# mLSTM heads of a two-block transformer: values product with tokens on partitions, denominators and norm as columns

**Trace summary.** One profiled execution on the slowest core, in us unless ns is written; L12 is line 12 of the kernel. 1 busy time (PEld: TensorE's weight loads), 2 busy tenths in 40 slices (PEclk: granted clock), 3 DMA queues, 4 the chain that ended last, 5 costly groups with the idle time before them and its releaser, 6 DMA issues.

```text
span 2340.6 us, 26933 instructions
## 1 busy us (share of the span) xinstructions
PE 2216.8 (95%) x10044; PEld 1780.8 (76%) x10044; DVE 1270.9 (54%) x1970; ACT 820.8 (35%) x1194; POOL 101.2 (4%) x79
## 2 busy tenths in 40 slices
PE   6999999999999999999999999998786999999998
PEld 6888888777666778778888878887554867888886
DVE  7886776764555443443333376656565454443443
ACT  4522222232323442242222254444453334332332
POOL 3000000100000000100000030000000101000001
PEclk9999999999999999999999999999897999999999
DMA  7654554422212223223323222112111312333332
GB/s 287 233 189 148 178 188 152 167 77 72 73 54 63 81 73 99 87 76 99 99 90 99 88 93 64 55 55 81 54 54 34 119 45 81 100 99 93 104 91 72
DMA packets 65108, 237.83 MB, mean 102 GB/s; under 512 B 7328, under 2 KB 7456, under 8 KB 64240
## 3 DMA queue, kind: packets, MB, share of 16 engines
q1 hardware_dynamic: 61344, 220.90, 29.0%
q0 software_dynamic: 2512, 13.47, 1.8%
q10 hardware_dynamic: 1152, 2.10, 0.2%
HBM read 232.21 MB, written 4.23 MB: 101 GB/s over the span
## 4 chain that ended last, share of the span: by engine, by line
PE 81%; DVE 11%; ACT 5%; issue 2%; DMA 1%; SPq 0%; DVEq 0%; ACTq 0%
PE bank L1777 22%; PE bank L1778 22%; PE bank L1779 22%; PE bank L2075 2%; PE bank L1814 2%; DVE work L1061 2%; PE bank L1816 2%; PE bank L1815 2%; PE bank L1952 1%; DVE wlo L1052 1%; PE bank L1977 1%; ACT work L694 1%; ACT whi L531 1%; DVE work L1227 1%; PE bank L2151 1%
## 5 line engine op out<-in xcount | busy, mean ns | idle before, releaser
L1777 PE MATMUL bank<-hhi,whi 128*128 128x512 f32 x1536 | 613.6, 399 | 5.8 <-DVE hlo L1098 3.1
L1052 DVE TENSOR_TENSOR wlo<-raw,whi 128x1024 fp32r<-128x1024 f32 (+1 forms) x353 | 430.7, 1220 | 324.5 <-ACT whi L531 322.1
L1779 PE MATMUL bank<-hhi,wlo 128*128 128x512 f32 x1536 | 601.1, 391 | 0.0
L1778 PE MATMUL bank<-hlo,whi 128*128 128x512 f32 x1536 | 601.1, 391 | 0.0
L531 ACT ACTIVATE whi<-raw 128x1024 fp32r<-128x1024 f32 (+1 forms) x353 | 368.0, 1043 | 475.7 <-PE bank L1779 411.2
L1777 PE MATMUL bank<-ghi,whi 128*128 128x512 f32 (+1 forms) x976 | 372.9, 382 | 18.2 <-DVE wlo L1052 14.7
L1778 PE MATMUL bank<-glo,whi 128*128 128x512 f32 (+1 forms) x976 | 368.8, 378 | 0.0
L1779 PE MATMUL bank<-ghi,wlo 128*128 128x512 f32 (+1 forms) x976 | 368.7, 378 | 0.0
L1777 PEld LDWEIGHTS bank<-hhi,whi 128*128 128x128 f32 x1536 | 290.2, 189 | 79.0 <-issue 12.6
L1779 PEld LDWEIGHTS bank<-hhi,wlo 128*128 128x128 f32 x1536 | 289.7, 189 | 61.6
L1778 PEld LDWEIGHTS bank<-hlo,whi 128*128 128x128 f32 x1536 | 290.2, 189 | 60.6 <-issue 2.9
(11 more groups left out here) (264 smaller groups left out, 2017.7 us busy)
## 6 DMA issues: line engine op xcount, KB each, us to landing
raw<-w SPq DMA_DIRECT2D x393, 512.0 KB, 3.6
work<-w SPq DMA_DIRECT2D x16, 512.0 KB, 7.2
raw<-w SPq DMA_DIRECT2D x16, 384.0 KB, 3.1
work<-rows_hbm POOLq DMA_DIRECT2D x8, 512.0 KB, 5.9
xT<-x_t POOLq DMA_DIRECT2D x1, 2048.0 KB, 10.8
kv_hbm<-work POOLq DMA_DIRECT2D x2, 1024.0 KB, 4.4
work<-kv_hbm POOLq DMA_DIRECT2D x2, 1024.0 KB, 6.0
y_t<-xT ACTq DMA_DIRECT2D x8, 256.0 KB, 2.2
```

The source lines that it names most:

```text
L1052: nc.vector.tensor_tensor(wlo[v % 2][:, 0:kc * P], raw[u % 4][:, 0:kc * P], whi[v % 2][:, 0:kc * P].bitcast(F32), ALU.subtract).then_inc(w ...
L1777: nc.tensor.matmul(dst, wh[:, ws], hi[:, c, :], start=c == 0, stop=False)
L1778: nc.tensor.matmul(dst, wh[:, ws], lo[:, c, :], start=False, stop=False)
L1779: ins = nc.tensor.matmul(dst, wl[:, ws], hi[:, c, :], start=False, stop=c == kc - 1)
```

**Old kernel.**

| | before |
|---|---|
| time, median of 3 | 2348.64 us (2343.47 to 2349.5) |
| profiled execution | 2342.4 us, span 2340.6 us |
| TensorE busy | 2216.8 us (95%) |
| VectorE busy | 1270.9 us (54%) |
| ScalarE busy | 820.8 us (35%) |
| mean granted TensorE clock | 0.98 of full |

**Reference program.**

```python
# mlstm_scan, one chunk
log_d = cum[..., :, None] - cum[..., None, :] + igc[..., None, :]
...
d_mat = jnp.exp(log_d - m_t[..., None])
scores = jnp.einsum('bhtd,bhsd->bhts', qc, kc) * d_mat
num = (jnp.einsum('bhts,bhse->bhte', scores, vc)
       + w_inter[..., None] * jnp.einsum('bhtd,bhde->bhte', qc, c_st))
den = jnp.sum(scores, axis=-1) + w_inter * jnp.einsum('bhtd,bhd->bht', qc, n_st)
h_out = num / jnp.maximum(jnp.abs(den), jnp.exp(-m_t))[..., None]
# token_mixer
h_m = mlstm_scan(forward) + flip_seq(mlstm_scan(backward))
mlstm_out = head_rmsnorm(from_heads(h_m), mlstm_g, MLSTM_HEADS) * jax.nn.sigmoid(m_o)
return jnp.concatenate([hgrn_out, mlstm_out], axis=-1) @ w_out
```

**Modification.** The values product is turned round: a 128x128 block of decayed scores is the stationary operand, and 128 values plus a column of ones move past it, so that numerators come out with tokens on partitions and the denominator as a 129th column. Denominators, their floors (turned into columns by 16 small matmuls, in place of a DMA broadcast) and the norm's sums are then columns. ScalarE scales the forward half, VectorE adds the backward half, ScalarE takes the norm, and TensorE transposes the result back. The convolution taps of the next head are cut into pieces and put earlier or between other work, and the orders of all three engines are changed to match. The diff, cut (of the orders only the first head's on VectorE is shown):

```diff
+        def token_out(dr, j, n):
+            at_ = (j % 2) * (P + 1)
+            return bank[((6, 7), (5, 3))[dr][j // 2]][:, at_:at_ + n]
...
-                for k in range(4):
-                    at_ = 32 * k + NB * (k % 2)
+                for k in range(2):
+                    at_ = 32 * k + NB * k
                     pool.dma_start(rows_hbm[k], gate_rows[at_:at_ + NB, :]).then_inc(rows_out, 16)
-                pool.wait_ge(rows_out, 64)
+                pool.wait_ge(rows_out, 32)
                 for h in range(NH2):
                     if h == 0:
                         pool.wait_ge(op_src, NH2 - 1)
                     else:
                         pool.wait_ge(s_exp, NB * h)
-                    pool.dma_start(neg_m, spread(0, h)).then_inc(neg_m_in, 16)
-                    if h == 0:
-                        pool.wait_ge(o2_done, NH2)
-                    else:
-                        pool.wait_ge(ml_step, ML_STEPS * h)
-                    pool.dma_start(em, spread(2, h)).then_inc(em_in, 16)
...
-            def magnitudes(h):
-                if h > 0:
-                    act.wait_ge(hnorm_t, NH2 + h)
-                for dr in range(2):
-                    act.wait_ge(nd_done, 2 * h + dr + 1)
-                    nc.scalar.activation(ml_h[dr], bank[(5, 3)[dr]][:], ACT.Abs).then_inc(abs_done, 1)
...
+            def forward(h):
+                act.wait_ge(den_step, 4 * h + 4)
+                if h > 0:
+                    act.wait_ge(tok_turned, h)
+                for j in range(NB):
+                    nc.scalar.activation(tok[:, j, :], token_out(0, j, P), ACT.Copy,
+                                         scale=den_col[:, j:j + 1]).then_inc(fwd_done, 1)
+            def token_norm(h):
+                for j in range(NB):
+                    act.wait_ge(both_done, NB * h + j + 1)
+                    ins = nc.scalar.activation(square[0][:, j * P:(j + 1) * P], tok[:, j, :], ACT.Square,
+                                               accum_out=square_col[:, j:j + 1])
+                ins.then_inc(tok_sq, 1)
+                act.wait_ge(tok_sq, h + 1)
+                nc.scalar.activation(square_col, square_col, ACT.Ln, bias=eps_col[:, 0:1],
+                                     scale=1.0 / P).then_inc(tok_root, 1)
+                act.wait_ge(tok_root, 2 * h + 1)
+                nc.scalar.activation(square_col, square_col, ACT.Exp, scale=-0.5).then_inc(tok_root, 1)
+                act.wait_ge(tok_root, 2 * h + 2)
+                for j in range(NB):
+                    ins = nc.scalar.activation(tok[:, j, :], tok[:, j, :], ACT.Copy, scale=square_col[:, j:j + 1])
+                ins.then_inc(tok_done, 1)
...
-                link(stt(gate_rows[64 + 32 * dr:72 + 32 * dr, :], R["t"], -1.0, R[f"cum{dr}"], ALU.mult, ALU.subtract))
+                link(stt(R[f"cum{dr}"], R["t"], -1.0, R[f"cum{dr}"], ALU.mult, ALU.subtract))
...
-                head_out(NH2 + h, ml_h[0], "mlstm_g", ml[h % 2]["o"])
+                dve.wait_ge(tok_turned, h + 1)
+                stt(opnd[h % 2][:], bank[4][:], vcol("mlstm_g", h), ml[h % 2]["o"], ALU.mult, ALU.mult).then_inc(op_src, 1)
...
-            def steps(h):
-                n = ML_STEPS * h
-                dve.wait_ge(em_in, 16 * (h + 1))
+            def denominators(h):
+                dve.wait_ge(nd_done, h + 1)
                 for dr in range(2):
-                    dve.wait_ge(abs_done, 2 * h + dr + 1)
-                    nc.vector.tensor_tensor(ml_h[dr], ml_h[dr], em[:, dr, :], ALU.max).then_inc(ml_step, 1)
-                    dve.wait_ge(ml_step, n + 3 * dr + 1)
-                    nc.vector.reciprocal(ml_h[dr], ml_h[dr]).then_inc(ml_step, 1)
-                    dve.wait_ge(ml_step, n + 3 * dr + 2)
-                    nc.vector.tensor_tensor(ml_h[dr], bank[6 + dr][:], ml_h[dr], ALU.mult).then_inc(ml_step, 1)
-                dve.wait_ge(ml_step, n + 6)
-                nc.vector.tensor_tensor(ml_h[0], ml_h[0], ml_h[1], ALU.add).then_inc(ml_step, 1)
+                    for i in range(2):
+                        at_ = NB * dr + 2 * i
+                        den = token_out(dr, 2 * i, 2 * P + 2).rearrange("p (j f) -> p j f", f=P + 1)[:, :, P:P + 1]
+                        ins = nc.vector.tensor_copy(den_col[:, at_:at_ + 2].unsqueeze(2), den)
+                ins.then_inc(den_step, 1)
+                if h == 0:
+                    dve.wait_ge(floor_done, 1)
+                dens, larger = (c.rearrange("p (d j) -> p d j", j=NB) for c in (den_col, den_max))
+                dve.wait_ge(den_step, 4 * h + 1)
+                stt(larger, dens, -1.0, view(floor_col[:, h:h + 1], [8 * NB + 4, 2], [8, NB]), ALU.mult,
+                    ALU.max).then_inc(den_step, 1)
+                dve.wait_ge(den_step, 4 * h + 2)
+                nc.vector.tensor_tensor(larger, larger, dens, ALU.max).then_inc(den_step, 1)
+                dve.wait_ge(den_step, 4 * h + 3)
+                nc.vector.reciprocal(den_col, den_max).then_inc(den_step, 1)
+            def both(h):
+                for j in range(NB):
+                    dve.wait_ge(fwd_done, NB * h + j + 1)
+                    stt(tok[:, j, :], token_out(1, j, P), den_col[:, NB + j:NB + j + 1], tok[:, j, :], ALU.mult,
+                        ALU.add).then_inc(both_done, 1)
...
             split_next(U + 5)
+            dve.wait_ge(o2_done, NH2)
+            taps(1, 0, 5)
+            hg_out(NH2 - 1)
             unit_evac(U + 5)
             decayed(0, 0)
             split_next(U + 6)
-            hg_out(NH2 - 1)
             operand_lo(J_Y2 + NH2 - 1, NH2 - 1)
             decayed(0, 1)
-            after_unit(U + 6)
-            taps(1, 0, 4)
+            taps(1, 5, 8)
             decayed(0, 2)
-            taps(1, 4, 10)
+            unit_evac(U + 6)
+            split_next(U + 7)
+            taps(1, 8, 10)
             masked_rows(1)
             decayed(0, 3)
-            after_unit(U + 7)
-            steps(0)
-            after_unit(U + 8)
+            unit_evac(U + 7)
+            denominators(0)
+            split_next(U + 8)
+            both(0)
...
+                    ins = nc.tensor.matmul(bank[7][:, at_:at_ + 8], row[f"cum{dr}"][0:8, b * P:(b + 1) * P],
+                                           ident[0:8, 0:8], start=True, stop=True)
+            ins.then_inc(floor_in, 1)
...
-            def num_den(h, b):
+            def values_over(h, b):
                 pe.wait_ge(s_done, NB * h + b + 1)
                 if b == 0:
                     pe.wait_ge(vtok_done, 2 + NH2 + h + 1)
                     if h > 0:
-                        pe.wait_ge(ml_step, ML_STEPS * h)
+                        pe.wait_ge(both_done, NB * h)
                     else:
                         pe.wait_ge(hnorm_t, NH2)
-                v = ml[h % 2]["v"][:, b * P:(b + 1) * P]
-                last = b == NB - 1
+                        pe.wait_ge(floor_done, 1)
+                first = ((0, 0), (0, 2), (0, 0), (2, 2))
+                final = ((1, 1), (3, 3), (3, 1), (3, 3))
                 for dr in range(2):
                     t0, t1, at_ = s_range(dr, b)
-                    for lhs, dst in ((v, bank[6 + dr]), (ones, bank[(5, 3)[dr]])):
-                        if dr == 1 and b > 0:
-                            nc.tensor.matmul(dst[:, 0:b * P], lhs, sT[h % 2][:, at_:at_ + b * P], start=False, stop=False)
-                        own = b * P - t0 if dr == 1 else 0
-                        ins = nc.tensor.matmul(dst[:, t0 + own:t1], lhs, sT[h % 2][:, at_ + own:at_ + t1 - t0], start=b == 0,
-                                               stop=last)
-                    if last:
-                        ins.then_inc(nd_done, 1)
+                    for j in range(t0 // P, t1 // P):
+                        i, d = 2 * dr + j // 2, at_ + j * P - t0
+                        ins = nc.tensor.matmul(token_out(dr, j, P + 1), sT[h % 2][:, d:d + P], ml[h % 2]["v"][:, b, :],
+                                               start=(b, j) == first[i], stop=(b, j) == final[i])
+                if b == NB - 1:
+                    ins.then_inc(nd_done, 1)
+            def turn_back(h):
+                pe.wait_ge(tok_done, h + 1)
+                if h < NH2 - 1:
+                    pe.wait_ge(vtok_done, 2 + NH2 + h + 2)
+                else:
+                    pe.wait_ge(op_src, NH2 + h)
+                for j in range(NB):
+                    ins = nc.tensor.transpose(bank[4][:, j * P:(j + 1) * P], tok[:, j, :], ident)
+                ins.then_inc(tok_turned, 1)
```

More of the change, by code:

```diff
@@ L40 @@
 EVENTS = 3 + LEVELS + 1
-ML_STEPS = 7
 MLP_PARTS = 4
@@ L199, in build @@
         scT = place(NB * (S + P))
-        ml = [{"q": place(S + 4), "k": place(S + 4), "v": place(S), "o": place(S)} for _ in range(2)]
+        ml = [{"q": place(S + 4), "k": place(S + 4), "v": place(NB, P + 1), "o": place(S)} for _ in range(2)]
         gate_rows = place(S)
+        floor_col = place(2 * NB * 8)
```

(220 more changed lines are left out.)

**Effect.** Faster: a run takes 2.9% less time than it did.

| | before | after |
|---|---|---|
| time, median of 4 | 2348.86 us (2343.47 to 2349.5) | 2278.31 us (2274.2 to 2285.56) |
| ratio to before | | 0.9708 (0.9678 to 0.9738) |
| profiled span | 2340.6 us | 2272.4 us |
| mLSTM stretch in the profiled run | 197.18 us | 129.49 us |

What follows compares the result with a forecast made beforehand. The forecast took the mLSTM stretch to be bound by waits through VectorE's denominator work, not by TensorE's pace. Savings of 22, 8, 8 and 7 us summed to 45 us, giving 2303 us, between 2278 and 2327 us.

Steps and rivals of the forecast that it cites:

- Denominator work off the chain: mLSTM heads: wide VectorE steps give way to column operations, taking 5 to 6 us a head off, about 22 us.
- Taps moved: mLSTM stretch: convolution taps, 18 us in all, move into earlier waits; 8 us of them counted as gain.
- Ones products: TensorE in the mLSTM heads: 80 blocks of 128 columns go, 17 us in all, 8 us on the path.
- Clock: TensorE in the mLSTM stretch: with fewer gaps the granted clock rises from 0.86, counted as 7 us.
- Small activations and table loads: ScalarE: 48 further activations, 19 us less the wide ones that go, plus table loads, taken as within the other counts.
- The rival that the forecast named: In-order ScalarE holds splits and next head's decays behind denominator waits: 5 us more a head, 2369 us; chance of slower 0.05.

**Why the prediction was right in its direction, and what it left out.**

The forecast was 2303 us, 45 us off, in a range from 2278 to 2327 us; the kernel took 2278.31 us, 70.5 us off, at the very edge of that range. TensorE was waiting and was freed, as forecast. The sum lacked a term of some 26 us, so that the time still lies inside the range, by 0.3 us, is luck.

The main cause of the outcome is two things of about equal size. The first is the narrow operations (denominators and norm as columns, no ones products). In the order of before they shorten the mLSTM stretch by 32.0 us, from 197.2 to 165.2 us: TensorE idles 11.8 us less, and is busy 20.2 us less. The second is the new order. It shortens the stretch by another 35.7 us, to 129.5 us: TensorE idles 27.0 us less, and the same matmuls take 8.6 us less at a clock of 0.96 in place of 0.89. With TensorE's order alone put back the stretch is 155.3 us, so 25.8 us of the order's part are the order on TensorE.

Term by term:

- **Denominator work off the chain, 22 us.** The mechanism holds. With the wide steps done on a quarter of their columns, in the kernel before, 28.6 us came off the time; in the trace 21.6 us of it are TensorE's idle time, and the rest is its busy time at a clock of 0.93 in place of 0.86, which the forecast counted apart. The two lengths behind the term were both too short. The forecast set 10.2 us of steps against 5 us from the last value to the summed head. In the trace of before that way took the first head 17.3 us (1659.80 to 1677.09 us), and in the trace of after 7.4 us (last values end at 1647.81 us, sum at 1655.25 us), of which ScalarE's queue is 4.8 us (column reciprocal done at 1648.94, first scaling at 1653.73). Less of the saving reached TensorE: with all the new operations in the old order its idle time fell by 11.8 us. The norm now stands ahead of the transposes, 5.2 us at the first head (sum at 1659.25, last scaling ends at 1664.46 us, with TensorE's order put back), where the head sum waited for the squares alone.
- **Taps moved, 8 us.** Right. Putting only the taps back into the kernel after made the stretch 10.1 us longer and the time 8.7 us, with the taps of two heads in one piece where before had them in two.
- **Ones products, 8 us on the path.** About right for the kernel as it stood: cutting 48 of the 80 blocks took 6.1 us off the time (4 to 10 us). (80 blocks at 0.2 us are 16 us and not the 17 us that the forecast wrote; the sum used the 8 us alone.) By the trace 48 blocks are 10.4 us of work at full clock, so a part was hidden under other engines' work, as the forecast said. In the new order 17.8 us of added values products lengthened the stretch by 14.0 us. That less is hidden there is likely but not shown, as 4 to 10 us reach from well under half to the full price.
- **Clock, 7 us.** The granted clock rose from 0.86 to 0.96, and TensorE's busy time in the stretch fell by 28.8 us. By the traces, at full clock, five values blocks and five ones blocks took 2.16 us before, and five values blocks with their column, ten instructions, 1.11 us after. That is 34.6 us against 17.8 us for the 16 such sets of the four heads. A head sum took 0.87 us and a head's transposes 0.44 us, 1.7 us less for four heads. The remaining 10 us go to the clock, by this count. The change of order, which leaves the matmuls as they are, shows 8.6 us of busy time with the clock's rise from 0.89 to 0.96.
- **Small activations and table loads.** Right that they cost little in busy time: ScalarE is busy 95.5 us, from 92.8 us. In latency they count: of the 12.2 us for which the first head is under way, with TensorE's order put back, two table loads of the norm are 2.6 us.
- **What failed: the order on TensorE, no term at all.** The forecast read the wait ahead of the head sum as a part of the denominator steps that would shrink with them. But TensorE takes its program in order, and what stood at that place before was the head sum, ahead of the next head's blocks, with waits of 24.8 us over three of the heads. With the new operations and the old order on all engines the waits at that place are still 14.7 us. With the old order on TensorE alone the transposes that turn a head back wait there for 22.2 us over the four heads, since a head comes ready late, the first one 12.2 us after its last value, norm included. In the new order, with two more blocks of the next head in between for the first two heads and other work for the rest, they wait 0.4 us. The narrower steps shortened the latency; it was the new place that took it off TensorE's path.

The rival that the forecast named, ScalarE holding up the next head, is there in small: those 4.8 us in its queue. It cost nothing at the first head in after, where TensorE has other work until the head is ready. Putting two wide reciprocals a head back shows the same from the other side: 9.2 us of the 26.8 us were absorbed.

Whether the new order would have paid with the wide steps all still in place was not tried. So the split of 32 and 36 us holds for the sequence operations first, order second. The nearest run is the one with two wide reciprocals a head in the new order: its stretch is 147.1 us, 18.1 us shorter than that of the narrow operations alone in the old order.

In a stretch like this the idle time ahead of an instruction on the busiest engine has two owners. The first is the work that it waits for, which a shorter operation shrinks. The second is its place in the program. In the trace of before TensorE waited 11.7 us ahead of the first head's sum, and the profile named only the engine that it waited for. The narrower operations alone left 8.2 us of this wait; in the new order, with other work first, nothing is left of it.

**What to carry to other kernels.**

When an engine waits in order for a result with a long chain over other engines, price two cures apart: a shorter chain, and a later place for the instruction that waits, with independent work ahead of it. Turning a reduction so that its results are columns makes the operations on it nearly free (0.20 us for a reciprocal of 3.35 us), but the latency across queues stays (12.2 us here at the first head). And what work costs on an engine depends on how much the engine waits: with its waits mostly gone, 17.8 us of added matmuls cost 14.0 us here. So a saving should be priced in the kernel as it will be.

**What the runs showed of the hardware.**

- A reciprocal on 128x512 took VectorE 3.35 us, where a sum of the same shape took 0.69 us, 4.9 times less; on 128x8 it took 0.20 us. The Trainium skill, "VectorE: DVE Perf Modes", section "First, the fixed hardware budget", says that a reciprocal is an iterative division with a repeat count of 8. The trace agrees that it costs several times a sum; the factor of the whole instructions is 4.9 here.
- ScalarE's squares with a sum as a second output are two instructions each. Groups by line of after:

```profile
L887 ACT ACTIVATE square<-work 128x128 f32<-128x128 f32 x16 | 4.7, 310 | 0.0
L887 ACT ACTIVATION_READ_ACCUMULATOR square<-work 128x1 f32 x16 | 3.2, 202 | 0.0
```

- In each column norm, Ln and the Exp behind it both loaded a table, 1.28 us each, for four columns of work:

```profile
L891 ACT ACT_TABLE_LOAD x4 | 5.1, 1283 | 0.1
L894 ACT ACT_TABLE_LOAD x4 | 5.1, 1283 | 0.1
```

The Trainium skill, "ScalarE: Activation LUTs", section "Table sets: the hidden batching unit", counts Ln followed by Exp as a single load, since one set holds both. This program's trace shows two, and the measurement decides: 10.2 us of ScalarE's time in the stretch go to them.
